# A two-layer decoder trunk: modulation batches summed on VectorE and turned by column-tiled row sums, and a split by halves before the experts

## What was changed

Batch (0, 1) moves from PE to VectorE: three of its eight sums stand before the rotation of the queries (`rope`), five behind it, ahead of the first attention's steps. Its accumulator lies over the two gate tiles, whose bias rows are therefore loaded later. Batch (0, 2) keeps PE, at other steps. For all batches that VectorE sums, the new `ada_rows` sums the 128 partitions with four column-tiled matmuls against 32 columns of ones; ScalarE copies the result, and `ada_combine` treats it as it does a batch multiplied on PE. The batches of layer 1 are summed in the order 0, 1, 2, with their sums and stages at other points of the dense block. Behind the last attention, the counting matmuls of the routing take bfloat16 operands, three small VectorE operations stand earlier, and the gathered tokens are split in two halves, so that the first half of the products waits for the first half of the split alone. In the last region each tile is aligned to 128 bytes.

```diff
-ADA_ATTENTION = {0: (2, 2, 1, 1, 1, 1, 0, 0, 0, 0, 2, 2, 1, 1, 1, 1), 1: ()}
-ADA_DENSE = {0: 1, 1: 1, 2: 2, 3: 1, 4: 1, 5: 1, 6: 1, 7: 1, 8: 1, 9: 2, 10: 1, 11: 1, 12: 1, 13: 1, 14: 2, 15: 2, 16: 2, 17: 2}
-
-ADA_VECTOR = ((1, 0), (1, 2), (1, 1))
+ADA_ATTENTION = {0: (0, 0, 0, 0, 0, 0, 1, 1, 1, 1, 1, 0, 1, 0, 1, 1), 1: ()}
+ADA_DENSE = {0: 1, 1: 1, 2: 2, 3: 1, 4: 1, 5: 1, 6: 1, 7: 1, 8: 1, 9: 2, 10: 1, 11: 1, 12: 1, 13: 1, 14: 2, 15: 1, 16: 1, 17: 1, 18: 2, 19: 1}
+
+ADA_VECTOR = ((0, 1), (1, 0), (1, 1), (1, 2))
...
+        if l == 0:
+            ada([(0, 1, k) for k in range(ADA_UNITS)])
...
+        acc_gates = at_offset("acc_gates", [P, UNIT], F32, top[0] - 2 * size([P, D]))
...
-        acc_of_batch = {(1, 0): acc_a, (1, 1): acc_a, (1, 2): acc_b}
+        acc_of_batch = {(0, 1): acc_gates, (1, 0): acc_a, (1, 1): acc_b, (1, 2): acc_a}
...
-        IN_STAGES = {(1, 1): (1, 2, "cols"), (1, 2): (1, 2, 2), (1, 3): (1, 2, 3)}
-        DENSE_STAGES = {1: (0, 2, 2), 3: (0, 2, 3), 9: (1, 0, "cols"), 19: (1, 1, "cols"), 21: (1, 1, 0)}
-        DENSE_TAKES = {1: (0, 2, 2), 2: (0, 2, 3), 5: (1, 0, "cols"), 10: (1, 1, "cols")}
+        IN_STAGES = {(1, 0): (1, 2, 2), (1, 1): (1, 2, 3)}
+        DENSE_ROWS = {8: (1, 0), 14: (1, 1), 21: (1, 2)}
+        DENSE_STAGES = {1: (0, 2, 2), 3: (0, 2, 3), 9: (1, 0, "cols"), 15: (1, 1, "cols"), 17: (1, 1, 0), 19: (1, 1, 1)}
+        DENSE_TAKES = {1: (0, 2, 2), 2: (0, 2, 3), 5: (1, 0, "cols"), 8: (1, 1, "cols"), 9: (1, 1, 0), 10: (1, 1, 1)}
...
+                if name == ("ada", 0, 2, 5):
+                    sp.wait_ge(ada_rowed, 1)
                     sp.dma_start(gate_a[:], b_ada[0:1, 2 * D:3 * D].broadcast_to([P, D])).then_inc(gate_a_row, 16)
                     sp.dma_start(gate_f[:], b_ada[0:1, 5 * D:6 * D].broadcast_to([P, D])).then_inc(gate_f_row, 16)
...
-                i = pe_batches.index((l, b))
-                act.wait_ge(unit_done, Unit(("ada", l, b, ADA_UNITS - 1)).done)
+                i = ada_batches.index((l, b))
+                if (l, b) in ADA_VECTOR:
+                    act.wait_ge(ada_rowed, ADA_VECTOR.index((l, b)) + 1)
+                else:
+                    act.wait_ge(unit_done, Unit(("ada", l, b, ADA_UNITS - 1)).done)
                 if i >= 2:
-                    act.wait_ge(ada_comb, ada_last[pe_batches[i - 2]])
+                    act.wait_ge(ada_comb, ada_last[ada_batches[i - 2]])
                 nc.scalar.activation(ada_p[:, i % 2, :], ADA, ACT.Copy).then_inc(ada_part, 1)
...
+                if j in (4, 7):
+                    ada_partials(1, (j - 4) // 3)
...
+            ada_partials(1, 2)
...
+                if l == 0:
+                    for k in range(3):
+                        ada_sum(0, 1, k)
                 dve.wait_ge(acc_act, acc_free[acc_of[("uq", l, 1)]][1])
                 q4 = qfull[:].rearrange("p t (h d) -> p t h d", d=MD)
                 q1, q2 = q4[:, :, :, QK:QK + HALF], q4[:, :, :, QK + HALF:MD]
                 rope(q1, q2, q1, q2, [P, TILES, MLA_HEADS, HALF], False).then_inc(roped, 1)
+                if l == 0:
+                    for k in range(3, ADA_UNITS):
+                        ada_sum(0, 1, k)
...
+                    nc.vector.tensor_copy(before_b[:], const("before")).then_inc(router_split, 1)
+                    nc.vector.memset(ones_b[:], 1.0).then_inc(router_split, 1)
...
-            ada_take(1, 1, 0)
             gated_add(gate_f, [(b, b // 2, slice((b % 2) * NB, (b % 2 + 1) * NB)) for b in range(4)], FFN_ADDED,
                       [(first_done, FIRST_FFN + b) for b in range(3)] + [(unit_done, Unit(("C", BLOCKS - 1)).done)])
-            ada_take(1, 1, 1)
+            ada_take(1, 2, "cols")
...
+            nc.vector.tensor_copy(token_col[:, :, 0], col("token")).then_inc(token_cols, 1)
+            nc.vector.tensor_copy(slot_base[:], col("slot_base")).then_inc(token_cols, 1)
+            nc.vector.tensor_tensor(home_of[:], col("slot_base")[:, 0:1], col("slot_base")[:, 1:2], ALU.add).then_inc(home_ready, 1)
...
             def split_gathered(base):
-                dve.wait_ge(xg_evac, base * 2 + 2)
-                nc.vector.tensor_copy(xg_hi[:], xg32[:]).then_inc(xg_split, 1)
-                dve.wait_ge(xg_split, base * 2 + 1)
-                nc.vector.tensor_tensor(xg_lo[:], xg32[:], xg_hi[:].bitcast(F32), ALU.subtract).then_inc(xg_split, 1)
+                for b in range(2):
+                    cs = slice(4 * b, 4 * b + 4)
+                    dve.wait_ge(xg_evac, base * 2 + (b + 1))
+                    nc.vector.tensor_copy(xg_hi[:, cs, :], xg32[:, cs, :]).then_inc(xg_split, 1)
+                    dve.wait_ge(xg_split, base * 4 + (2 * b + 1))
+                    nc.vector.tensor_tensor(xg_lo[:, cs, :], xg32[:, cs, :], xg_hi[:, cs, :].bitcast(F32), ALU.subtract).then_inc(xg_split, 1)
...
+            def ada_rows(l, b):
+
+                pe.wait_ge(ada_summed, vector_unit[unit_of[("ada", l, b, ADA_UNITS - 1)]])
+                pe.wait_ge(ada_used, ada_last[ada_batches[ada_batches.index((l, b)) - 1]])
+                for g in range(4):
+                    ins = nc.tensor.matmul(ADA[32 * g:32 * g + 32, :], ones[:, 0:32], acc_of_batch[(l, b)][:, g * NB:(g + 1) * NB],
+                                           start=True, stop=True, tile_position=(0, 32 * g))
+                ins.then_inc(ada_rowed, 1)
+
             def ada_combine(l, b, stage):
 
-                if (l, b) in ADA_VECTOR:
-                    acc = acc_of_batch[(l, b)]
-                    pe.wait_ge(ada_summed, vector_unit[unit_of[("ada", l, b, ADA_UNITS - 1)]])
-                    pe.wait_ge(ada_used, ada_stage[(l, b, stage)] - 1)
-                    if stage == "cols":
-                        for c in range(4):
-                            for g in range(4):
-                                ins = nc.tensor.matmul(ADA[:, 4 * c + g:4 * c + g + 1], acc[:, g * NB + c * P:g * NB + (c + 1) * P], ones[:, 0:1],
-                                                       start=True, stop=True)
-                    else:
-                        ins = nc.tensor.matmul(ADA, ones[:], acc[:, stage * NB:(stage + 1) * NB], start=True, stop=True)
-                    ins.then_inc(ada_comb, 1)
-                    return
-                i = pe_batches.index((l, b))
+                i = ada_batches.index((l, b))
...
-                combines = {7: (0, 1, "cols"), 8: (0, 1, 0), 9: (0, 1, 1), 18: (0, 2, "cols")} if l == 0 else {}
+                combines = {2: (0, 1, "cols"), 4: (0, 1, 0), 5: (0, 1, 1), 18: (0, 2, "cols")} if l == 0 else {}
...
+                    if (l, s) == (0, 0):
+                        ada_rows(0, 1)
...
+                if point in DENSE_ROWS:
+                    ada_rows(*DENSE_ROWS[point])
...
-            ada_combine(1, 1, 1)
+            ada_combine(1, 2, "cols")
...
-            sel = [sel_t[:, t, 0:EXPERTS] for t in range(TILES)]
-            nc.tensor.matmul(bank[7][:, 0:8], const("before"), sel[0], start=True, stop=True)
-            nc.tensor.matmul(bank[7][:, 8:16], const("before"), sel[1], start=True, stop=False)
-            nc.tensor.matmul(bank[7][:, 8:16], ones[:], sel[0], start=False, stop=True)
-            nc.tensor.matmul(bank[7][:, 16:24], ones[:], sel[0], start=True, stop=False)
-            nc.tensor.matmul(bank[7][:, 16:24], ones[:], sel[1], start=False, stop=True).then_inc(placed_ps, 1)
+            sel = [sel_b[:, t, :] for t in range(TILES)]
+            nc.tensor.matmul(bank[7][:, 0:8], before_b[:], sel[0], start=True, stop=True)
+            nc.tensor.matmul(bank[7][:, 8:16], before_b[:], sel[1], start=True, stop=False)
+            nc.tensor.matmul(bank[7][:, 8:16], ones_b[:], sel[0], start=False, stop=True)
+            nc.tensor.matmul(bank[7][:, 16:24], ones_b[:], sel[0], start=True, stop=False)
+            nc.tensor.matmul(bank[7][:, 16:24], ones_b[:], sel[1], start=False, stop=True).then_inc(placed_ps, 1)
...
-                pe.wait_ge(xg_split, p * 2 + 2)
+                pe.wait_ge(xg_split, p * 4 + 2)
...
+                    if j == 0:
+                        pe.wait_ge(xg_split, p * 4 + 4)
```

More of the change, by code:

```diff
@@ L84, in ada_in_attention @@
     for s, n in enumerate(ADA_ATTENTION[l]):
-        out[s] = [(l, (1 if l == 0 else 2) + i // ADA_UNITS, i % ADA_UNITS) for i in range(k, k + n)]
+        out[s] = [(l, 2, i) for i in range(k, k + n)]
         k += n
@@ L93, in ada_in_dense @@
     for point, n in ADA_DENSE.items():
-        out[point] = [(*ADA_VECTOR[i // ADA_UNITS], i % ADA_UNITS) for i in range(k, k + n)]
+        out[point] = [(*ADA_VECTOR[1 + i // ADA_UNITS], i % ADA_UNITS) for i in range(k, k + n)]
         k += n
@@ L176, in build @@
     with ExitStack() as ctx:
+        experts_region = False
         top = [(nc.sbuf_base + 63) // 64 * 64]
@@ L190, in sb @@
             t = at_offset(name, shape, dt, top[0])
-            top[0] += size(shape, dt)
+            top[0] += (size(shape, dt) + 127) // 128 * 128 if experts_region else size(shape, dt)
             return t
```

(29 more changed lines are left out.)

## The program it belongs to

```python
def reference(x, c, positions, w_ada, b_ada, ...):
    cond = jax.nn.silu(c)
    for l in range(DEPTH):                                   # DEPTH = 2
        mod = cond @ w_ada[l] + b_ada[l]                     # 1024 -> 6 * 1024
        sh_a, sc_a, gt_a, sh_f, sc_f, gt_f = jnp.split(mod[:, None, :], ADA_CHUNKS, axis=-1)
        h = rms_norm(x, g_attn[l]) * (1.0 + sc_a) + sh_a
        x = x + (1.0 + gt_a) * token_mixer(h, positions, l, ...)   # 4 differential + 8 latent heads
        h = rms_norm(x, g_ffn[l]) * (1.0 + sc_f) + sh_f
        if l % 2 == 0:
            y = swiglu(h, ffn_w1[l // 2], ffn_w3[l // 2], ffn_w2[l // 2])   # D_FF = 2816
        else:
            y = moe_ffn(h, moe_router[l // 2], ...)          # 2 of 8 experts for each token
        x = x + (1.0 + gt_f) * y
    return rms_norm(x, g_final)
```

## Baseline

| | us |
|---|---|
| median of three runs | 1369.94 (1368.85 to 1370.75) |
| profiled execution | 1371.07, span 1369.1 |
| PE / VectorE / ScalarE busy | 1281.1 / 1082.1 / 873.4 |
| chain that ended last | PE 78%, issue 10%, VectorE (DVE) 6%, ScalarE (ACT) 3%, DMA 2% |

### Profiler output for the unedited kernel

The page is one execution under the profiler, slowest core; times in us unless marked ns, Lnnn a source line. Parts: engine busy times, 40 slices in busy tenths (PEclk is TensorE's granted clock), DMA queues, the critical chain, the costliest instruction groups (busy, mean ns, idle before and its releaser), DMA issues.

```text
span 1369.1 us, 19306 instructions
## 1 busy us (share of the span) xinstructions
PE 1281.1 (94%) x6159; PEld 1035.7 (76%) x6159; DVE 1082.1 (79%) x1458; ACT 873.4 (64%) x1344; POOL 33.5 (2%) x53
## 2 busy tenths in 40 slices
PE   5999889999989997769999999999999999999996
PEld 1886567888868786558878788788788787887884
DVE  5654667778845456679899999899999998998997
ACT  2645643444425475357877777878878778778784
POOL 0000000000000000000000000000000000000000
PEclk9999989999998998779999999999999999999999
DMA  9967657878934420359999999999999999999980
GB/s 361 391 248 297 247 185 284 322 292 328 354 112 143 166 111 14 141 193 373 374 382 369 376 383 370 358 398 382 370 372 378 380 371 377 379 365 372 395 362 32
DMA packets 66291, 414.32 MB, mean 303 GB/s; under 512 B 6976, under 2 KB 13376, under 8 KB 19264
## 3 DMA queue, kind: packets, MB, share of 16 engines
q1 hardware_dynamic: 63664, 404.22, 76.5%
q0 software_dynamic: 2304, 8.39, 1.6%
q10 hardware_dynamic: 272, 1.05, 0.2%
HBM read 404.46 MB, written 9.18 MB: 302 GB/s over the span
## 4 chain that ended last, share of the span: by engine, by line
PE 78%; issue 10%; DVE 6%; ACT 3%; DMA 2%; SPq 1%; DVEq 0%; POOL 0%; ACTq 0%; POOLq 0%
PE bank L1487 23%; PE bank L1489 23%; PE bank L1488 23%; DMA raw<-in_w_static 2%; DVE w_lo L487 2%; PE bank L1552 2%; PE bank L1749 1%; PE bank L1614 1%; PE bank L1643 1%; PE bank L1505 1%; ACT w_hi L481 1%; PE bank L1529 1%; PE bank L1627 1%; PE bank L1844 1%; DVE tmp L1262 0%
## 5 line engine op out<-in xcount | busy, mean ns | idle before, releaser
L487 DVE TENSOR_TENSOR w_lo<-raw,w_hi 128x1024 fp32r<-128x1024 f32 (+2 forms) x662 | 764.1, 1206 | 125.9 <-ACT w_hi L481 120.4
L481 ACT ACTIVATE w_hi<-raw 128x1024 fp32r<-128x1024 f32 (+2 forms) x662 | 649.4, 1043 | 65.1 <-PE bank L1489 64.3
L1487 PE MATMUL bank<-w_hi,xg_hi 128*128 128x512 f32 x704 | 284.5, 404 | 4.3 <-DVE xg_lo L1397 4.3
L1489 PE MATMUL bank<-w_hi,xg_lo 128*128 128x512 f32 x704 | 276.0, 392 | 0.0
L1488 PE MATMUL bank<-w_lo,xg_hi 128*128 128x512 f32 x704 | 275.2, 391 | 0.0
L1487 PE MATMUL bank<-w_hi,TH 128*128 128x512 f32 (+2 forms) x400 | 160.5, 401 | 2.9 <-ACT TH L694 2.2
L1488 PE MATMUL bank<-w_lo,TH 128*128 128x512 f32 (+2 forms) x400 | 157.2, 393 | 0.0
L1489 PE MATMUL bank<-w_hi,TL 128*128 128x512 f32 (+2 forms) x400 | 156.7, 392 | 0.0
L1487 PEld LDWEIGHTS bank<-w_hi,xg_hi 128*128 128x128 f32 x704 | 132.6, 188 | 29.0 <-issue 4.7
L1489 PEld LDWEIGHTS bank<-w_hi,xg_lo 128*128 128x128 f32 x704 | 132.6, 188 | 28.8
L1488 PEld LDWEIGHTS bank<-w_lo,xg_hi 128*128 128x128 f32 x704 | 133.0, 189 | 24.7
(11 more groups left out here) (299 smaller groups left out, 1199.0 us busy)
## 6 DMA issues: line engine op xcount, KB each, us to landing
raw<-in_w_moe SPq DMA_DIRECT2D x264, 1024.0 KB, 4.9
raw<-in_w_static SPq DMA_DIRECT2D x103, 1024.0 KB, 6.6
raw<-in_w_static SPq DMA_DIRECT2D x8, 576.0 KB, 7.2
raw<-in_w_static SPq DMA_DIRECT2D x4, 768.0 KB, 16.1
y_scr<-consts SPq DMA_DIRECT2D x4, 512.0 KB, 7.4
results<-y_scr SPq DMA_DIRECT2D x4, 512.0 KB, 7.4
x<-in_x SPq DMA_DIRECT2D x1, 1024.0 KB, 7.9
gate_a<-in_b_ada SPq DMA_DIRECT2D x2, 512.0 KB, 10.0
```

Of the source, the lines that this page charges most:

```text
L481: nc.scalar.activation(w_hi[:, u.hi_slot, hs], raw[:, u.slot, cs], ACT.Copy).then_inc(hi_ready, 1)
L487: nc.vector.tensor_tensor(w_lo[:, u.slot, cs], raw[:, u.slot, cs], w_hi[:, u.hi_slot, hs].bitcast(F32), ALU.subtract).then_inc(lo_ready, 1)
L1487: nc.tensor.matmul(dst, hi, wh, start=first, stop=False)
L1489: return nc.tensor.matmul(dst, lo, wh, start=False, stop=last)
```

## Measured

The kernel needs nearly the same time, 0.37% more.

The changed kernel is slightly slower: 1373.57 us, the median of 20 runs (1366.97 to 1383.47), against 1370.49 us for 20 runs of the kernel before (1367.79 to 1371.5). The ratio on record is 1.0037, with a 95% interval of 1.0022 to 1.0052; the two medians alone give 1.0022, or 3.1 us. The profiled execution took 1382.86 us, with a span of 1381.0 us, so it is one of the longer ones; its span is 11.9 us above that of before.

A forecast was written before the change was run, and what follows sets the result against it. PE was taken to set the pace where the change acts, carrying 78% of the chain that ended last. Dense stage and projections 11 us, first attention zero, routing about 4 us: 15 us less, 1355.5 us predicted, range 1349 to 1363.

The forecast's parts named there:

- The first attention: First attention: PE loses 6.8 us of work, VectorE gains about 18 us of sums; counted as zero.
- overhang: First attention: VectorE's sums beyond its idle time, about 6.5 us, move the attention's start.
- a case against the forecast: First attention and experts: late sums idle PE 18 us, lower clock, loading paces experts; 1374 us, slower given 0.08.
- The wide row sums: Dense stage and projections: three combines 5 us less in all, clock drops gone, about 6 us; sum 11 us.
- Routing and gathering: Behind the last attention: bfloat16 counting 1.5 us, halved split 2 us, moved copies 0.3 us; about 4 us less.

## Looking back

### Why the prediction was wrong

The forecast was 1355.5 us, 15 us faster; measured was 1373.57 us, 3.1 us above the kernel before by medians (ratio 1.0037). The main cause is the place of the experts' tiles in on-chip memory, which no term of the sum held. Three new bfloat16 tiles take 640 bytes for each partition and push `token_of`, `silu`, `act_f` and `expert_aT` further on. The kernel before with nothing but 640 unused bytes at that place took 1377.89 us against 1370.62, and the time from the first to the last product of its experts was 769.1 us against 760.0. The other way round, the changed kernel with its first VectorE batch, batch (0, 1), back on PE fell from 1371.26 to 1363.65 us when the three tiles were placed last (on two chips; 8.4 us by the ratios to the kernel before). That is 7 to 8 us by the times; in the changed kernel's profile it is 11.2 us. The second cause is the move of that batch to VectorE ahead of the first attention, worth 7.2 us between two kernels on one chip, and about 3 us when the 20 runs of the result are taken for the changed kernel.

Step by step:

- **The experts' pace was taken as given.** This is the step that failed most. The prediction started the experts earlier and let the rest follow unchanged. In the profiled executions both kernels start the experts at 595.1 us, so the gains and losses ahead of them cancel, and 11.2 us were lost in them: in windows from 650 to 950 us, 1346 matmuls at clock 1.00 in the changed kernel, 1366 before. No view of before could have shown this number; the full diff showed that tiles move, and the risk was not named. Why a place costs PE 6 to 7 ns on the mean product of the down projection (half buffers of 1394 and 1402 ns instead of 1360) is not shown, nor which of the moved tiles it is. The slow half buffers (six products each) are both of the down projection, whose stationary operand is `expert_aT`, and the ones beside it. The Trainium skill, SBUF — State Buffer, section "SBUF: two separate sides", says that PE, ScalarE and VectorE's dedicated ports "never wait on anyone". If that is read to mean that a tile's place is free, the measurement decides against it: a shift of 640 bytes alone made the kernel 0.58% slower.

- **The first attention was counted as zero.** The prediction set 6.8 us less PE work against VectorE finishing the sums about 6.5 us later than its idle time could hide. That overhang was judged right: VectorE took up the first scores at 117.1 us instead of 111.1. What was missed is what it does to PE. PE waited 2.9 and 2.8 us, had nothing to fill the gap since its own products had been moved away, and its granted clock was 0.50 from 120 to 130 us. The output projection began 8.3 us later than before. With the batch back on PE, the experts began 8.0 us earlier and the time fell from 1378.43 to 1371.26 us on one chip. With seven of the eight sums cut to 8 columns, the clock stayed at 1.00 and the experts began 12.9 us earlier. The clock drop was named only as part of a case against the forecast. How long it lasts differs between executions: with the same order of work and waits of 2.9 and 4.4 us, a kernel with the old routing was back at 1.00 from 120 us on, and its output projection began at 168.4 us, as before the change. Counted from a PE step that all kernels share ahead of the sums, the move cost 2 to 3 us in that execution and 8 to 9 us in the two profiles of the changed kernel. The Trainium skill, TensorE: Matmul & The Clock Gate, section "What's actually happening", says that the default state is throttled and that activity releases it. The trace agrees as far as the drop behind a wait goes; but PE was busy for all of 120 to 130 us and stayed at 0.50.

- **The wide row sums were forecast at 11 us and gave about 7.** The 128 partitions of a summed batch are now added in wide column-tiled matmuls instead of 32 one-column ones. Each such combine went from 3.6 to 2.0 us, and the slow stretches behind the one-column matmuls went too (clock 1.00 from 250 to 400 us). But the dense block with what follows it up to layer 1's first product won 4.6 us and the projections 2.8. Two gate stages that had stood behind the last products of the block, in a time when PE waited, now stand between products and cost 1.1 us each. In the projections another one is gone from a time when PE waited: PE now waits 2.05 us at 464 us instead of 1.19, and its clock from 464 to 468 us is 0.57 instead of 1.00. Then the second attention took 3.7 us more (46.7 to 50.4 us), most of it by the clock of one stretch, first before and then in the changed kernel:

```profile
498.00:505.00 7.00, 7.00 (x54) 6.43 (x54) 6.72 (x21) 5.71 (x22) 0.00 (x0) 1.00 0.01 2
```

```profile
498.00:505.00 7.00, 6.82 (x26) 5.76 (x27) 4.73 (x14) 4.86 (x20) 0.00 (x0) 0.54 0.00 0
```

  At half the matmuls in 7 us, this stretch is worth about 3 us (an estimate from these rows). The kernel before with shifted tiles, whose code there is unchanged, took 48.8 us, so about 2 of the 3.7 can come without any change. Why the clock falls there is open.

- **Routing and gathering were forecast at 4 us and gave 3.5** (34.1 to 30.6 us from layer 1's last product to the experts' first). With this part undone it was 34.6. The parts of this step were slightly better than forecast, about 2.2 us from the start of counting to the row index and 2.2 us from the gathered rows to the first product, but 0.9 us more passed ahead of the counting.

- **The range and the chances.** A range up to 1363 and a chance of 0.08 for slower rested on one story against the forecast: 18 us of idle PE, a drop to the lower clock, and transfers that pace the experts, together 1374 us. That this is next to the measured 1373.57 is luck. Only the drop came: PE's two waits were 5.7 us, and the experts' pace changed without a change in waiting.

With both losses removed, the batch on PE and the tiles placed last, the kernel took 1363.65 us, 7 us below the kernel before. About half of the forecast gain was there; the kernel as changed could not show it. What makes the changed kernel's times lie 16 us apart is settled in part only. The mean granted clock goes with it: 0.965 to 0.969 in the ten of its 20 runs below 1373 us, 0.958 to 0.965 in nine of the ten longer ones. In the first attention the clock accounts for about 6 of the 8.3 us between two profiles with the same order of work. But the kernel with the narrow sums, whose PE kept its clock there, still spread over 13 us, and the two kernels with the batch on PE over 7 and 3.

### What to carry to other kernels

When a change adds or drops an on-chip tile, look at what lies behind it: place new small tiles last, or measure a plain shift by itself before the change is judged. When work is moved off the engine that sets the pace, ask what that engine has left to do while it waits for the mover; here, in some executions, the lower clock behind a short wait cost more than the wait itself. And check that stages moved earlier do not leave a time when the engine was waiting anyway.

### What the runs showed of the hardware

- A shift of 640 bytes for each partition in some tiles, with the instructions unchanged, slowed PE at a granted clock of 1.00: 1350 instead of 1366 matmuls in 300 us, products of the down projection mostly 228 to 241 ns apart instead of 226 or 227, and no wait in the trace. The eight profiles divide without overlap: the experts took 769.1 to 771.7 us where the tiles are shifted (five) and 760.0 to 761.6 us where they are not (three).
- In the same order of work, the half-rate stretch of PE behind a wait differed from one execution to another: the granted clock from 120 to 130 us was 0.50 behind waits of 2.9 and 2.8 us, with PE busy for all 10 us, and 1.00 in another kernel's execution behind waits of 2.9 and 4.4 us.
